# Seven changes of order, and fifteen mixed-stage value panels multiplied in high and low parts, in a two-layer diffusion trunk

### Which function is being tuned?

```python
h = modulate(rmsnorm(x, g_mix), shift1, scale1)
z = h @ w_in                      # 10 blocks of 1024 columns
merged = g0 * y_conv + g1 * y_att + g2 * y_four
x = x + gate1 * (merged @ w_o)
h = modulate(rmsnorm(x, g_ffn), shift2, scale2)
x = x + gate2 * peer_ffn(h, w_pq, sub_keys, peer_u, peer_v)

def peer_ffn(h, w_pq, sub_keys, peer_u, peer_v):
    q = (h @ w_pq)                # 8 heads, 2 x 128
    ...                           # top 16 of 128 x 128 experts by head: e_idx, gate
    ub = take(peer_u, e_idx)      # 16384 experts of 1024
    a = gelu(einsum('tkd,td->tk', ub, h)) * gate
    return einsum('tk,tkd->td', a, take(peer_v, e_idx))
```

### What was edited?

Fifteen of the 32 value panels of the mixed stage (every second one, all but the last) are no longer multiplied in plain fp32: ScalarE copies the activations (`a_hi`) and the panel (`v_hi`) to fp32r, VectorE makes `a_lo`, GpSimd makes `v_lo`, and TensorE makes 24 products. The copies have one buffer each.

The changes of order:
1. At the start VectorE computes two of the eight scale columns that TensorE computed, the loads are reordered, and bias, gain and the norm's reciprocal come ahead of the modulation, in the loop at the end of the layer before; ScalarE's squares come at the head of a layer.
2. The first pair of panels of a stage: the second panel's low products are interleaved with the arriving blocks.
3. The pair ahead of `w_o` gets an order of its own (`late_pair`).
4. The last key scores of a query group come behind the first projection of the next.
5. ScalarE stores those scores there too.
6. VectorE makes the first one-hots of the gates before it waits for the scores.
7. The last gating of the plain value panels comes before a row of the prompt.

```diff
@@ -206,6 +208,11 @@
     eq1, o = place("eq1", o, 2 * BATCH * CHUNK, F16)
     hot1, o = place("hot1", o, 2 * BATCH * PARTS * CHUNK, F16)
     assert eq_end <= o
+    v_hi, at = place("v_hi", eq_end - 2 * 2 * HK * TOPK, D, F32R)
+    v_lo, at = place("v_lo", at, D, F32R)
+    a_hi, at = place("a_hi", at, TD, F32R)
+    a_lo, at = place("a_lo", at, TD, F32R)
+    assert at <= o
     route_t, o = place("route_t", o, 2 * TD, F16)
     gate_t, o = place("gate_t", o, PARTS * TD, F16)
     gate_f, o = place("gate_f", o, TD)
...
@@ -418,6 +433,10 @@
         eng.tensor_tensor(col(split_lo, s % 2, D), col(raw, slot, D), col(split_hi, s % 2, D).bitcast(F32),
                           ALU.subtract).then_inc(lo_ready[s], 1)
 
+    def splits_v(w):
+
+        return w % 2 == 1 and w // 2 < SPLIT_V
+
     def carry(eng):
 
 
...
@@ -455,22 +474,26 @@
         sp.dma_start(c_cols[:, :], c_cols_in).then_inc(c_cols_loaded, 16)
         sp.dma_start(silu_c[:, :], c_in.broadcast_to([P, 2 * D])).then_inc(c_loaded, 16)
         load_first(0)
-        load_columns(0)
+        load_columns(2)
         load_first(1)
-        load_columns(1)
+        load_columns(3)
         load_first(2)
         load_first(3)
+        load_columns(4)
+        load_columns(5)
         for dst, src in ((x, x_in), (ident, ident_in), (iota, iota_in), (mask, mask_in), (gfin, g_final),
                          (vec, vecs)):
             sp.dma_start(dst[:, :], src).then_inc(consts_loaded, 16)
-        load_columns(2)
-        load_columns(3)
         for s in range(SLOTS):
             sp.wait_ge(first_used[s], 1)
             load_first(SLOTS + s)
-            load_columns(SLOTS + s)
-        for s in range(SLOTS):
+            if s % 2:
+                load_columns(6 + s // 2)
+        for s in range(FIRST_EXTRA):
             sp.wait_ge(first_used[s], FIRST_G)
+            load_first(KT + s)
+        for s in (2, 3, 0, 1):
+            sp.wait_ge(first_used[s], first_uses(s))
 
         def load(g, s):
             sp.dma_start(col(raw, s, D), panels[g * SLOTS + s, :, :]).then_inc(panel_loaded[s], 16)
...
@@ -637,12 +660,49 @@
                     pe.wait_ge(lo_ready[0], split_at(l, local, 0))
                 last = mm(bank[0][:, 0:T], col(col(split_lo, 0, D), kk, P), col(rhs_hi, kk), start=False,
                           stop=(kk == KT - 1))
-            last.then_inc(panel_used[0], 1)
-            pe.wait_ge(lo_ready[1], split_at(l, local, 1))
-            for kk in range(KT):
+                if kk == KT - 1:
+                    last.then_inc(panel_used[0], 1)
+                if kk == 2:
+                    pe.wait_ge(lo_ready[1], split_at(l, local, 1))
+                if kk >= 2:
+                    mm(bank[1][:, 0:T], col(col(split_lo, 1, D), kk - 2, P), col(rhs_hi, kk - 2), start=False, stop=False)
+            for kk in (KT - 2, KT - 1):
                 last = mm(bank[1][:, 0:T], col(col(split_lo, 1, D), kk, P), col(rhs_hi, kk), start=False,
                           stop=(kk == KT - 1))
             last.then_inc(panel_used[1], 1)
+
+        def late_pair(l, name, rhs_hi, rhs_lo, arriving):
+
+            local = FIRST[name]
+            early, end = range(KT - 1), KT - 1
+
+            def high(s, kk):
+                pe.wait_ge(arriving[0], arriving[1] + kk + 1)
+                w_hi = col(col(split_hi, s, D), kk, P)
+                mm(bank[s][:, 0:T], w_hi, col(rhs_hi, kk), start=(kk == 0), stop=False)
+                mm(bank[s][:, 0:T], w_hi, col(rhs_lo, kk), start=False, stop=False)
+
+            def low(s, kk, stop=False):
+                return mm(bank[s][:, 0:T], col(col(split_lo, s, D), kk, P), col(rhs_hi, kk), start=False, stop=stop)
+
+            def begin(s):
+                pe.wait_ge(bank_free[s], l * PROJ + local + 1)
+                pe.wait_ge(hi_ready[s], split_at(l, local, s))
+                for kk in early:
+                    high(s, kk)
+
+            begin(0)
+            pe.wait_ge(lo_ready[0], split_at(l, local, 0))
+            for kk in early:
+                low(0, kk)
+            begin(1)
+            high(0, end)
+            low(0, end, stop=True).then_inc(panel_used[0], 1)
+            high(1, end)
+            pe.wait_ge(lo_ready[1], split_at(l, local, 1))
+            for kk in early:
+                low(1, kk)
+            low(1, end, stop=True).then_inc(panel_used[1], 1)
 
         pe.sem_inc(panel_used[0], 1)
         pe.sem_inc(panel_used[1], 1)
...
@@ -658,12 +718,12 @@
             last.then_inc(first_scales, 1)
 
         pe.wait_ge(c_cols_ready, 1)
-        for n in range(SLOTS):
+        for n in range(FIRST_EXTRA, 6):
             first_scale(n)
         pe.wait_ge(consts_loaded, CONSTS * 16)
         for kk in range(KT):
             add_squares(1, kk, 2)
-        for n in range(SLOTS, KT):
+        for n in range(6, KT):
             first_scale(n)
         with pe.Fori(0, DEPTH) as l:
             first_pair(l, "ccx", h_hi, h_lo, (hlo_ready, l * 16))
@@ -783,7 +843,7 @@
             pe.wait_ge(y2_lo, (l + 1) * 8)
             stage(l, "four_out", f_hi, f_lo)
 
-            first_pair(l, "o", u_hi, u_lo, (mlo_ready, l * KT))
+            late_pair(l, "o", u_hi, u_lo, (mlo_ready, l * KT))
             for n in range(2, KT):
                 project(l, FIRST["o"] + n // SLOTS, n % SLOTS, u_hi, u_lo)
                 add_squares(2 * l + 2, n - 2, 4, n_is_mid=True)
...
@@ -808,14 +868,15 @@
             for s in range(2, SLOTS):
                 keys(0, s - 2)
                 project(l, FIRST["pq"], s, h_hi, h_lo)
-            for s in range(2, SLOTS):
-                keys(0, s)
+            keys(0, 2)
             with pe.Fori(1, COUNT["pq"]) as i:
                 for s in range(SLOTS):
                     project(l, i + FIRST["pq"], s, h_hi, h_lo)
                     if s:
                         keys(i, s - 1)
-                keys(i, SLOTS - 1)
+                    else:
+                        keys(i - 1, SLOTS - 1)
+            keys(COUNT["pq"] - 1, SLOTS - 1)
 
 
             pe.wait_ge(htmp_ready, l + 1)
...
@@ -892,9 +953,25 @@
                     scores_u(i + (FIRST["peer"] + EARLY_G), u)
                     build_gates(0, i, u)
 
-            def mixed(i, u):
+            def outputs_split(n):
+                pe.wait_ge(ahi_ready, l * SPLIT_V + n + 1)
+                pe.wait_ge(vhi_ready, l * SPLIT_V + n + 1)
+                for kk in range(KT):
+                    mm(out_of(kk), col(v_hi, kk, P), a_hi[:, :], start=False, stop=False)
+                pe.wait_ge(alo_ready, l * SPLIT_V + n + 1)
+                for kk in range(KT):
+                    mm(out_of(kk), col(v_hi, kk, P), a_lo[:, :], start=False, stop=False)
+                pe.wait_ge(vlo_ready, l * SPLIT_V + n + 1)
+                for kk in range(KT):
+                    m = mm(out_of(kk), col(v_lo, kk, P), a_hi[:, :], start=False, stop=False)
+                m.then_inc(v_used, 1)
+
+            def mixed(i, u, last=False):
                 scores_u(i + MIXED_G, u)
-                outputs_v(HALF + i * SLOTS + u, *v_seat(l, i, u))
+                if u % 2 and not (last and u == SLOTS - 1):
+                    outputs_split(i * (SLOTS // 2) + u // 2)
+                else:
+                    outputs_v(HALF + i * SLOTS + u, *v_seat(l, i, u))
 
             scores_u(MIXED_G, 0)
             pe.wait_ge(acts_gated, (l * CHUNKS + 1) * NB + 2)
...
@@ -978,12 +1057,17 @@
         act.wait_ge(consts_loaded, CONSTS * 16)
         act.wait_ge(ones_ready, 1)
         act.wait_ge(eps_ready, 1)
-        load_sqrt()
-        for kk in range(KT):
-            square(kk)
-        root_of(1, 2, T)
+
+        def squares_of(n):
+            load_sqrt()
+            for kk in range(KT):
+                act.wait_ge(x_updated, n * KT + kk + 2)
+                square(kk)
+
         with act.Fori(0, DEPTH) as l:
+            squares_of(l)
             split_panel_hi(l, 0, 0)
+            root_of(2 * l + 1, 2, T)
             split_panel_hi(l, 0, 1)
             shift_input(l, 0)
 
...
@@ -1120,22 +1204,29 @@
             root_of(2 * l + 2, 4, TT)
             shift_input(l, 1)
 
-            with act.Fori(0, COUNT["pq"]) as i:
+            def store_scores(i, s):
+                n = (l * COUNT["pq"] + i) * SLOTS + s
+                act.wait_ge(keys_done, n + 1 + 4)
+                act.wait_ge(sc_used, n + 1)
+                copy(col(sc, s), bank[4 + s][:, 0:T]).then_inc(sc_ready, 1)
+
+            def query_group(i, first=False):
                 local = i + FIRST["pq"]
-
-                def store_scores(s):
-                    n = (l * COUNT["pq"] + i) * SLOTS + s
-                    act.wait_ge(keys_done, n + 1 + 4)
-                    act.wait_ge(sc_used, n + 1)
-                    copy(col(sc, s), bank[4 + s][:, 0:T]).then_inc(sc_ready, 1)
 
                 def store_query(s):
                     out = product(l, local, s)
                     act.wait_ge(keys_done, (l * COUNT["pq"] + i) * SLOTS + s + 1)
```

(93 more changed lines are left out.)

### What does the profiler show before the change?

The page is one execution under the profiler, slowest core; times in us unless marked ns, Lnnn a source line. Parts: engine busy times, 40 slices in busy tenths (PEclk is TensorE's granted clock), DMA queues, the critical chain, the costliest instruction groups (busy, mean ns, idle before and its releaser), DMA issues.

```text
span 3129.3 us, 59725 instructions
## 1 busy us (share of the span) xinstructions
PE 3029.5 (97%) x20206; PEld 2896.2 (93%) x20208; DVE 2309.3 (74%) x4211; ACT 1073.3 (34%) x1952; POOL 1229.5 (39%) x822
## 2 busy tenths in 40 slices
PE   7999999899999999999989999999999999999998
PEld 6999999899999999889979999998999999998897
DVE  5389663488988567988855995436889876699887
ACT  3333442345533232123333344333455332311332
POOL 1343222358820334445424332133688014344542
PEclk8999999999999999999999999999999999999999
DMA  5477622335763899999935775132358449999996
GB/s 225 151 242 251 218 95 92 104 108 174 284 222 126 323 354 366 370 354 419 386 121 187 246 260 173 58 134 88 132 194 318 153 164 364 360 353 370 386 416 260
DMA packets 164125, 750.91 MB, mean 240 GB/s; under 512 B 18208, under 2 KB 22688, under 8 KB 122016
## 3 DMA queue, kind: packets, MB, share of 16 engines
q1 hardware_dynamic: 119520, 467.98, 41.5%
q0 software_dynamic: 36864, 268.45, 22.0%
q10 hardware_dynamic: 7616, 12.98, 1.3%
HBM read 745.68 MB, written 3.67 MB: 239 GB/s over the span
## 4 chain that ended last, share of the span: by engine, by line
PE 76%; DVE 11%; issue 5%; ACT 3%; DMA 2%; POOL 1%; DVEq 1%; SPq 0%; ACTq 0%; POOLq 0%
PE bank L591 16%; PE bank L584 16%; PE bank L585 16%; PE bank L851 14%; DVE rowbuf L1724 3%; DVE acc L1718 2%; PE bank L870 2%; PE bank L871 2%; PE bank L867 2%; ACT split_hi L413 2%; DVE hot L1772 1%; DVE split_lo L418 1%; PE bank L843 1%; DMA raw<-panels 1%; DVE eq L1764 1%
## 5 line engine op out<-in xcount | busy, mean ns | idle before, releaser
L584 PE MATMUL bank<-h_hi,split_hi 128*128 128x256 f32 (+1 forms) x3648 | 1059.5, 312 | 7.9 <-ACT act_t L1147 7.8
L585 PE MATMUL bank<-h_lo,split_hi 128*128 128x256 f32 (+1 forms) x3648 | 1038.1, 306 | 0.0
L418 POOL TENSOR_TENSOR split_lo<-raw,split_hi 128x1024 fp32r<-128x1024 f32 x256 | 648.2, 2534 | 879.6 <-ACT split_hi L413 878.3
L413 ACT ACTIVATE split_hi<-raw 128x1024 fp32r<-128x1024 f32 x512 | 542.9, 1061 | 1162.0 <-PE bank L591 910.1
L584 PEld LDWEIGHTS bank<-h_hi,split_hi 128*128 128x128 f32 x3648 | 694.6, 190 | 13.6 <-ACT act_t L1147 10.7
L585 PEld LDWEIGHTS bank<-h_lo,split_hi 128*128 128x128 f32 x3648 | 694.5, 190 | 1.5
L418 DVE TENSOR_TENSOR split_lo<-raw,split_hi 128x1024 fp32r<-128x1024 f32 x256 | 319.6, 1249 | 408.8 <-ACT split_hi L413 408.6
L591 PE MATMUL bank<-h_hi,split_lo 128*128 128x256 f32 (+1 forms) x3648 | 597.7, 306 | 4.1 <-POOL split_lo L418 4.1
L851 PE MATMUL bank<-act_t,raw 128*128 (+1 forms) x2560 | 582.9, 381 | 0.0
L591 PEld LDWEIGHTS bank<-h_hi,split_lo 128*128 128x128 f32 x3648 | 544.1, 190 | 5.9 <-POOL split_lo L418 5.9
L851 PEld LDWEIGHTS bank<-act_t,raw 128*128 128x128 f32 x2560 | 476.2, 191 | 58.6 <-issue 0.2
(11 more groups left out here) (212 smaller groups left out, 3481.1 us busy)
## 6 DMA issues: line engine op xcount, KB each, us to landing
raw<-panels SPq DMA_DIRECT2D x640, 512.0 KB, 4.1
mod_raw<-mod_panels SPq DMA_DIRECT2D x96, 512.0 KB, 4.3
act_t<-closing SPq DMA_DIRECT2D x32, 1024.0 KB, 8.9
raw<-closing SPq DMA_DIRECT2D x32, 1024.0 KB, 8.9
raw<-mod_panels SPq DMA_DIRECT2D x8, 512.0 KB, 10.1
first_cols<-mod_panels SPq DMA_DIRECT2D x8, 512.0 KB, 12.3
bias<-bias_in ACTq DMA_DIRECT2D x16, 256.0 KB, 2.7
rowbuf<-rows,row_ring POOLq DMA_INDIRECT x256, 9.0
```

Source lines behind the costliest of these rows:

```text
L413: nc.scalar.activation(col(split_hi, s % 2, D), col(raw, slot, D), ACT.Copy).then_inc(hi_ready[s], 1)
L418: eng.tensor_tensor(col(split_lo, s % 2, D), col(raw, slot, D), col(split_hi, s % 2, D).bitcast(F32), ALU.subtract).then_inc(lo_ready[s], 1)
L584: mm(out, w_hi, rhs(rhs_hi, kk), start=(kk == 0), stop=False)
L585: mm(out, w_hi, rhs(rhs_lo, kk), start=False, stop=False)
```

### What were the times without the change?

| | |
|---|---|
| time, median of 3 runs | 3128.95 us (3126.4 to 3132.26) |
| profiled execution: time, span | 3131.07 us, 3129.3 us |
| TensorE busy | 3029.5 us (97%) |
| VectorE, ScalarE, GpSimd busy | 2309.3 us (74%), 1073.3 us (34%), 1229.5 us (39%) |
| mixed stage, 1020 to 1215 us: DMA share, traffic | 0.92, 349 GB/s |
| closing pairs, 1375 to 1560 us: DMA share, traffic | 0.99, 408 GB/s |
| mixed stage: a panel's load, a gathered row's, issue to landing | 6.0 us, 8.7 us (medians) |
| start: four scale columns on TensorE after the squares | 34.3 to 44.7 us |

### What was predicted before the run?

It took TensorE's work plus its waits to bound the kernel: 3129 less 25 for reordering, plus 21 net stall loss, less 5 for earlier DMA stalls, gives 3120. Since stalls may shrink further, it said 3118 us, range 3092 to 3146.

### Did it help?

The kernel now needs 1.9% more time.

The kernel became slower: 3190.7 us (median, 3176.34 to 3198.19) against 3129.89 us in the same comparison, a ratio of 1.0192 (95% interval 1.0159 to 1.0224). The forecast was 3118 us, and the time lies above its range.

The account below looks back on a forecast made before the run.

Parts of the forecast that it names:

- The bound: Mixed stage: TensorE's work plus waits set the time; a split value panel takes 2.87 us, 0.6 less than plain 3.46.
- The stall: Mixed stages: TensorE waits about 1.3 us per split panel for late copies, 0.7 net, 30 times, 21 us lost.
- ScalarE's lateness: Mixed stage: ScalarE's value copy, behind the late score panel's split, comes 1.8 us late on average over eleven panels.
- GpSimd's subtraction: Mixed stage: GpSimd's subtraction, 2.5 us long, adds 0.7 us to the lateness per panel.
- strongest way to slower: Mixed stages: splits stay late, 2.5 us stall less 0.6 for 30 panels, 57 us, ending at 3161; slower had chance 0.26.
- The reordering: Whole kernel: the changes of order together gain 25 us.
- the wait for the gates' first one-hots: Gates: an earlier start of the one-hots gains 4 us.
- The start: Kernel start: the reciprocal's 2.57 us and two column panels fewer gain 5 us together.
- The query copies: ScalarE's query copies: the reordering gains 7 of 9.0 us.
- the last gating: Last gating of the plain value panels: the reordering gains 4 us.
- the pairs that multiply during arrivals: Panel pairs multiplied while their data arrive: the reordering gains about 4 us.
- the layer boundary: Between the layers: the reordering gains 1 to 2 us.

### Why the time rose, and where the prediction failed

**The main cause.** ScalarE copied the high part of the next value panel only after splitting the score panel two steps ahead, and that score panel was asked for behind the value panel and landed late. VectorE's `a_lo` stood behind the same panel. TensorE, which the kernel is bound by, waited 58.5 us for `v_hi` in 27 pauses, and its granted clock fell to 0.95 and 0.94 in the two mixed stages. With these two pieces of work moved ahead and nothing else changed, the kernel took 3122 us in place of 3191: 69 of the 77 us that the splits had cost (with the order changes kept and no panel split it took 3113).

**The bound.** The prediction said that TensorE bounds the kernel and that a split panel saves 0.6 us of 3.46. Right: with the two pieces of work moved ahead and each panel's load in the mixed stage cut to half its bytes (so that part of the output is left out), TensorE was busy 192.8 us in each mixed stage, against 201.2 and 200.9 with no panel split and whole loads: 8 us for fifteen panels. On why 24 split products beat 8 plain ones, the Trainium skill ("FP8 and Floating Point Precision", TensorE Precision Notes) says that true fp32 makes four passes through the array. The trace agrees in kind: one plain panel shows as 16 records in 3.46 us, 0.43 us for each of its 8 products, and one split panel as 24 in 2.87, 0.12 us each, so a plain product costs 3.6 split ones.

**The stall.** The prediction named the mechanism, with the engine, the order and the late panel, and priced it from the trace of before at 2.5 us a panel. Then it cut that to 1.3, because "a slower TensorE leaves the transfers more room". This is the first of the two steps that failed. The waits at the split products came to 65.7 us (58.5 for `v_hi`, 5.8 for `v_lo`, 1.4 for `a_lo`), 2.2 us for each of 30 panels. By part, the estimate before the cut had ScalarE's lateness nearly right (1.8 against 58.5 / 30, or 2.0) and GpSimd's subtraction too high (0.7 against 0.2). The DMA share did fall, from 0.91 to 0.75, but the panels landed no sooner: the median load of a panel in the mixed stage took 6.9 us, against 6.0 before. SyncE asks for the next value and score panel only when TensorE has finished the value panel two before, so a stalled TensorE also asks later. What SyncE waited for from 1009 to 1252 us after the change (total us, times, longest), and then from 1017 to 1220 us before (L966 are split value products, L912 and L851 plain ones):

```profile
SPq L499 <- PE bank L966: 116.6, 15, 9.8
SPq L499 <- PE bank L912: 87.6, 17, 9.6
```
```profile
SPq L476 <- PE bank L851: 158.9, 31, 9.6
```

That the late requests kept the stalls up is argued from this, not shown: no run asked for the panels earlier.

**The clock.** This is the second step that failed: the prediction had no term for it. In the mixed stages the granted clock fell from 1.00 to 0.95 and 0.94, and after a pause of 2.62 us it was 0.54 over three microseconds, near the lower of its two levels (1.2 of 2.4 GHz). Not every pause did that: after one of 1.76 us it stayed at 1.00 (1109 to 1113 us). TensorE took some 14 and 16 us more for the same work in the two stages, 1.0 us per split panel; the granted clock accounts for up to 12 us of the first. The Trainium skill ("TensorE: Matmul & The Clock Gate", What's actually happening) says that the array's clock is gated by how busy the engine has been recently. The trace agrees: slow products follow a pause (eight took 1.73 us after that of 2.62 us, and 1.12 just before it), and with the order mended and half loads, where TensorE waited 5.8 us for `a_lo`, the clock was 1.00 again.

**The sum.** Per split panel: 2.2 of waits, 1.0 of slower products, less 0.6, is 2.6 us net and not 0.7; 30 times that is 78 us. Less what TensorE idled there before, 2.4 us in both stages and not the 5 that the prediction took off, it is 76, as much as the two mixed stages grew. The cut of the stall was worth 27 us of the error, the clock 30. The prediction's own "strongest way to slower" took 2.5 us of stall a panel and ended at 3161; with 1.0 us a panel for the clock it would have been 3191, the measured time, but by luck: its stall was 9 us too high in all, and its reordering 7 us too good.

**The reordering.** Forecast 25 us, measured 18: with the order changes kept and no panel split the kernel took 3113.36 us against 3131.26. The mis-sized terms: the wait for the gates' first one-hots, priced at 4, was 2.2 and 2.8 us in the two layers and became 2.0 and 2.4 (all 32 waits for one-hots: 12.7 to 12.0). VectorE came to these one-hots without a pause, straight from a prompt row and a low split (at 882.3 us before and 875.0 after), so the wait for the scores, which was moved behind them, hadn't held them. The start, priced at 5, brought 1.8 (first product at 49.1 against 50.9): ScalarE's first split now waited for its panel until 40.2 us (36.9 before), and its root came behind that split (41.2 against 34.3). The query copies, priced at 7, gave 4.8 (9.0 to 4.2); the last gating, priced at 4, gave 3.1 (5.6 to 2.5). The rest of the 18 us, some 7, falls to the pairs that multiply during arrivals and the layer boundary, priced at 5 to 6 together; it wasn't measured apart.

**What was not seen.** That transfers cap the gain. With the two pieces of work moved ahead the mixed stages took 204.0 and 203.8 us, as long as with no split (203.6 and 202.1), at a DMA share of 0.94 with 351 GB/s from 1020 to 1200 us. Before the change it was at 0.92, so 4% more speed had hardly any transfers to feed it. When each panel of the stage brought half its bytes, the first stretch from the zeroing to the closing pairs took 340.8 us against 349.8 with no split, and the second 343.4 against 348.7. Part of that may be latency and not bandwidth; the runs don't separate the two. With half loads and the order of the change left as it was, the kernel took 3136 us, 35 more than the 3102 with both pieces moved ahead. In the profiled executions of the two, 24 us apart, TensorE's idle time in the mixed stages makes up 18.7 us and longer busy time 7.4, so the order costs something even when the panels land sooner.

### What carries over to other kernels?

When an engine that runs in program order gets new work for a near deadline, put it ahead of every wait for a later deadline; check each engine that touches the operand, since mending ScalarE alone gave back 36 of 77 us and exposed VectorE. Don't discount a stall because the transfers get room, if their requests are released by the engine that stalls, and add the clock: here 63 us of new idle time came with 30 us of slower products. Before making the compute of a stage cheaper, read its DMA share: here it was 0.92, and nothing was won until the panels brought half their bytes.

### What did the runs show of the hardware?

VectorE's accumulation of a prompt row (`acc`) took 1.28 us on average in the first mixed stage before the change. After it, in a step where GpSimd made `v_lo` at the same time, it took 2.99 us (start us, duration us, operation):

```profile
1124.82 2.65 POOL L1335 TENSOR_TENSOR v_lo<-raw,v_hi 128x1024 fp32r<-128x1024 f32 x1 [4.49 <-ACT v_hi L1014]
1125.56 2.99 DVE L1823 SCALAR_TENSOR_TENSOR acc<-rowbuf,coef,acc 128x1024 f32<-128x1024 f32 x1 [0.34 <-ACT coef L1247]
```

Over the first mixed stage its mean went from 1280 to 1878 ns. The groups of VectorE by shape in that stage (busy us, mean ns), before and then after:

```profile
L1718 DVE SCALAR_TENSOR_TENSOR acc<-rowbuf,coef,acc 128x1024 f32<-128x1024 f32 x38 | 48.6, 1280 | 7.6 <-ACT coef L1156 7.6
```
```profile
L1823 DVE SCALAR_TENSOR_TENSOR acc<-rowbuf,coef,acc 128x1024 f32<-128x1024 f32 x38 | 71.4, 1878 | 11.0 <-ACT coef L1247 10.8
L1829 DVE SCALAR_TENSOR_TENSOR rowbuf<-rowbuf,h 128x1024 f32<-128x1024 f32 x38 | 46.2, 1216 | 14.5 <-DMA rowbuf<-rows,row_ring 14.5
```

The Trainium skill ("SBUF — State Buffer", SBUF: two separate sides) says that the two engines share a port pair as an exclusive lock, which a VectorE operation with two SBUF inputs needs against a GpSimd operation that reads SBUF, and that the one that comes second waits for the whole instruction. The trace agrees for `acc`: in the step above it ended 1.1 us after `v_lo` did, about the time that it takes alone. It cost VectorE 23 us in a stage. Whether it delayed anything on TensorE's path wasn't tried alone.
